# The first norm's weights turned ahead of x, the table load moved to the start, and two splits of block one on GpSimd

## The chip, the cores and the metric

The kernel runs on one core of a Trainium2 chip. The metric is device time in microseconds (us), the median of several runs. Five engines work from queues of their own and meet at semaphores: TensorE (PE) multiplies, VectorE (DVE), ScalarE (ACT) and GpSimd (POOL) work on elements, and SyncE (SP) issues most DMAs.

## What is computed

One inference step of a trunk for two request groups with the same weights, 256 prompt positions and 8 sample positions, so T = 264 columns of width 2048. The first layer has windowed attention beside a short convolution, the second a chunked gating mixer; each has a squared-ReLU MLP. What matters here is the very first sublayer: a root-mean-square norm whose result goes through one combined input projection.

```python
def rmsnorm(x, g):
    xf = x.astype(jnp.float32)
    y = xf * lax.rsqrt(jnp.mean(xf * xf, axis=-1, keepdims=True) + EPS)
    return (y * g.astype(jnp.float32)).astype(x.dtype)
...
hp = rmsnorm(xp, g_mix_pre[i])
hs = rmsnorm(xs, g_mix_pre[i])
...
q, k, v, gate_b, gate_c, h_conv = split_even(h @ w_in)
```

## The kernel before

x stands with its 2048 channels on 16 tiles of 128 partitions and its 264 positions along each row. The 16 tiles are taken in 8 pairs (PAIRS, pair c is tiles 2c and 2c + 1; x3 stands for the copy of pair 3).

**Two halves of every operand.** Products have nearly the precision of full fp32, by three matmuls for each: an operand is split into a rounded part (hi) and the rest (lo), and hi·hi, hi·lo and lo·hi are summed in PSUM. ScalarE writes hhi = x·g rounded (hi_pair, L690) and whi, the weights rounded (w_hi, L648). VectorE writes hlo = x·g − hhi (lo_tile, L1108) and wlo = raw − whi (w_lo, L1073). The factor of the norm, one over the root, is not needed for the products: it is applied to the product when that is taken from PSUM.

**Blocks and quarters.** The projection's columns come in blocks of 256; n counts blocks, from 0 to 17 for this projection (the change's title calls the first, n = 0, block one). A block needs all 16 row tiles of the weights, in four quarters of 4 tiles (NQ, QK). Raw weights land in raw, four places of 1 MB: places 0 and 1 hold the two halves of block 0, places 2 and 3 those of block 1, and so on. There is one whi and one wlo of 16 tiles; the split of quarter q of block n + 1 waits until TensorE has used quarter q of block n (w_used). On TensorE, quarter (L1615 to L1617) waits for w_lo_ready to have reached 4n + q + 1, then issues 24 matmuls, for 4 tiles, 2 column halves and 3 products; during block 0 it waits for each hlo pair as well (h_ready).

**How the start runs.** SP issues the first half of x, the sample rows, the first half of block 0's weights, the second half of x, the second half of the weights and block 1's (load, load_x). ScalarE's queue issues the four norm weights (g_rows, 32 rows each) and two more. TensorE turns x by transposes (turn_x, L1715 and L1717) into PSUM; VectorE copies each turned pair to x (L1162). The norm weights, all 128 rows, are turned behind the first three pairs of x (L1725), and ScalarE copies them to gains (L724), which every hhi and hlo reads. Pairs 5 and 6 are turned behind quarter 0 of block 0, pair 7 behind quarter 1.

**What sets the order.** Each engine's queue is written by hand, and an engine works strictly through it. VectorE's loop has for each c: copy x of pair c, hlo of pair c − 2, wlo of quarter c − 2 while that is under 4; then hlo of the last pair, then the first two wlo of block 1. ScalarE's has for each c: hhi of pair c, whi of quarter c, squares of pair c − 1 (square_x, L699, into sq, which has two buffers), and at the end the splits of block 1 (next_hi). GpSimd sums the squares (sum_squares, L532 and L535): a buffer of sq is free for ScalarE when GpSimd has added it. It folds the two halves of the sum (L525), then makes masks. TensorE takes the mean (statistic, L1687) behind quarter 0 of block 1; ScalarE's root and VectorE's three steps make the factor, which the rotation of block 0 needs (L1300 to L1302), and behind that rotation stand the wlo of block 2 on VectorE.

Of the kernel before, what the change touches and what calls it, by code (L numbers as in the profile page):

```python
# [31 lines left out]
P = 128  # L32
# [53 lines left out]
def build(nc, io):  # L86
    ctx = ExitStack()
    with ctx:
# [139 lines left out]
        x_in = [sem(f"x_in{i}") for i in range(5)]  # L228
        g_in = sem("g_in")
# [278 lines left out]
        def _(pool):  # L508
# [50 lines left out]

            sum_squares(acc_pre, SQ_X0)  # L560
# [64 lines left out]
        def _(act):  # L625
# [89 lines left out]
            for n, name in enumerate(["g_mix_pre", "g_mix_post", "g_ffn_pre", "g_ffn_post"]):  # L715
                act.dma_start(g_rows[32 * n:32 * n + 32, 0, :],
                              io[name].rearrange("l (c p) -> (l c) p", p=P)).then_inc(g_in, 16)
# [4 lines left out]
            act.wait_ge(const_ready, 3)  # L722
            act.wait_ge(g_turned, 1)
            act.activation(gains[:, :, :].rearrange("p a b -> p (a b)"), ps[:, 0, 0:P], ACT.Copy).then_inc(g_ready, 1)  # L724
            act.wait_ge(g_ready, 1)
            for c in range(PAIRS):
                act.wait_ge(x_ready, c + 1)
                hi_pair(0, c)
                if c < NQ:
                    w_hi(0, 0, c)  # L730
                if c:
                    square_x(0, c - 1)
            square_x(0, PAIRS - 1)
# [324 lines left out]
        def _(dve):  # L1058
# [100 lines left out]
            for c in range(PAIRS + 1):  # L1159
                if c < PAIRS:  # L1160
                    dve.wait_ge(x_turned, c + 1)
                    dve.tensor_copy(x[:, 2 * c:2 * c + 2, :], ps[:, 2 + 2 * (c % 3):4 + 2 * (c % 3), 0:T]  # L1162
                                    ).then_inc(x_ready, 1)
                if c >= 2:
                    lo_pair(0, c - 2)
                if 2 <= c < 2 + NQ:
                    w_lo(0, 0, c - 2)
            lo_pair(0, PAIRS - 1)
            next_lo(0, 0, (0, 1))
# [433 lines left out]
        def _(pe):  # L1603
# [117 lines left out]
            pe.wait_ge(const_ready, 2)  # L1721
            for c in range(3):
                turn_x(c)
            pe.wait_ge(g_in, 16 * 4)
            pe.transpose(ps[:, 0, 0:P], g_rows[:, 0, :], ident[:, :]).then_inc(g_turned, 1)  # L1725
            turn_x(3)
            turn_x(4)
            for q in range(NQ):
# [15 lines left out]
            def even_task(n, q):  # L1744

                if (n, q) == (1, 0):
                    pe.wait_ge(sums_ready, ST_X0 + 1)
                    pe.wait_ge(g_ready, 2)
                    statistic(acc_pre)
                if (n, q) == (1, 1):  # L1750
# [327 lines left out]
```

## Time and profile before

| | |
|---|---|
| median of 3 runs | 2172.39 us (2170.96 to 2174.66) |
| profiled execution | 2173.65 us, span 2171.9 us |
| TensorE busy | 2139.7 us, 99% of the span |
| VectorE, ScalarE, GpSimd busy | 1284.2, 984.7, 211.0 us |
| granted TensorE clock, mean | 0.997 |

How to read it: the span goes from the first to the last instruction. A row of a timeline gives the start, the time taken, the engine, the line of the kernel, the operation with output and inputs, their shapes, how many equal instructions are merged, and in brackets the idle time before with what ended it. Merged instructions overlap a little, so the time of two is less than twice the time of one. An instruction counts as busy from its start to its end, whatever holds it up in between.

### The profile page before, as it was taken

To read this page: it belongs to the slowest core of one execution; us is meant where nothing else is said; L and a number is where in the kernel's file an instruction comes from. 1 tells how busy PE (TensorE), PEld (TensorE's weight loads), DVE (VectorE), ACT (ScalarE), POOL (GpSimd) and SP (SyncE) were. 2 spreads that over 40 slices of the span, in tenths; PEclk is the share of its full clock that TensorE was granted. 3 is DMA by queue.
4 is the path that set the end of the run, shared out by engine and by line. 5 is a ranking of instruction groups with operands and counts; after the bars stand their busy time and mean duration, and the time that the engine had idled before them with its cause. 6 is when DMAs were issued, how large, how long until landed. Compare 5 with 4: busy or idle time off the path is not lost.

```text
span 2171.9 us, 42899 instructions
## 1 busy us (share of the span) xinstructions
PE 2139.7 (99%) x17667; PEld 2122.5 (98%) x17667; DVE 1284.2 (59%) x1453; ACT 984.7 (45%) x1229; POOL 211.0 (10%) x162
## 2 busy tenths in 40 slices
PE   7999999999999999999999999999999999999998
PEld 6999999999999999999999999999999999999998
DVE  6566757654554455455576675575455545546777
ACT  5544545443443344344455564444344434434443
POOL 3001212000000000011223201200000000000111
PEclk9999999999999999999999999999999999999999
DMA  7753455555555665565546555655555556556552
GB/s 223 231 190 129 156 174 175 173 176 186 182 180 187 196 187 177 182 186 176 189 141 210 161 172 176 193 155 176 188 179 180 187 177 186 178 183 185 175 182 90
DMA packets 380792, 386.99 MB, mean 178 GB/s; under 512 B 6820, under 2 KB 378588, under 8 KB 380574
## 3 DMA queue, kind: packets, MB, share of 16 engines
q1 hardware_dynamic: 374610, 379.96, 56.6%
q10 hardware_dynamic: 6100, 5.87, 0.8%
q8 instruction: 60, 0.98, 0.2%
q14 instruction: 22, 0.18, 0.0%
HBM read 380.10 MB, written 5.71 MB: 178 GB/s over the span
## 4 chain that ended last, share of the span: by engine, by line
PE 93%; DVE 4%; POOL 1%; ACT 1%; issue 0%; DMA 0%; DVEq 0%; SPq 0%; POOLq 0%; ACTq 0%
PE ps L1615 30%; PE ps L1617 29%; PE ps L1616 29%; DVE hlo L1108 1%; PE ps L1660 1%; PE ps L1661 1%; PE ps L1671 1%; DVE wlo L1073 1%; POOL acc_pre L535 1%; DVE region L1360 0%; PE ps L2017 0%; ACT whi L648 0%; DVE xlo L1081 0%; PE ps L1863 0%; PE ps L1849 0%
## 5 line engine op out<-in xcount | busy, mean ns | idle before, releaser
L1073 DVE TENSOR_TENSOR wlo<-raw,whi 128x1024 fp32r<-128x1024 f32 x688 | 867.6, 1266 | 717.4 <-ACT whi L648 716.2
L648 ACT ACTIVATE whi<-raw 128x1024 fp32r<-128x1024 f32 x688 | 727.5, 1060 | 1014.8 <-PE ps L1617 1011.1
L1615 PE MATMUL ps<-hhi,whi 128*128 128x264 f32 x2944 | 842.6, 286 | 6.9 <-DVE hlo L1108 4.2
L1616 PE MATMUL ps<-hlo,whi 128*128 128x264 f32 x2944 | 835.1, 284 | 0.0
L1617 PE MATMUL ps<-hhi,wlo 128*128 128x264 f32 x2944 | 835.0, 284 | 0.0
L1615 PE MATMUL ps<-ahi,whi 128*128 128x264 f32 x2528 | 717.2, 284 | 0.4 <-DVE wlo L1073 0.4
L1616 PE MATMUL ps<-alo,whi 128*128 128x264 f32 x2528 | 715.4, 283 | 0.0
L1617 PE MATMUL ps<-ahi,wlo 128*128 128x264 f32 x2528 | 715.4, 283 | 0.0
L1615 PEld LDWEIGHTS ps<-hhi,whi 128*128 128x128 f32 x2944 | 555.5, 189 | 13.2 <-issue 6.5
L1617 PEld LDWEIGHTS ps<-hhi,wlo 128*128 128x128 f32 x2944 | 555.3, 189 | 0.0
L1616 PEld LDWEIGHTS ps<-hlo,whi 128*128 128x128 f32 x2944 | 555.1, 189 | 0.1
L1615 PEld LDWEIGHTS ps<-ahi,whi 128*128 128x128 f32 x2528 | 475.3, 188 | 1.1 <-DVE wlo L1073 0.6
L1617 PEld LDWEIGHTS ps<-ahi,wlo 128*128 128x128 f32 x2528 | 475.3, 188 | 0.0
L1616 PEld LDWEIGHTS ps<-alo,whi 128*128 128x128 f32 x2528 | 474.9, 188 | 0.0
L532 POOL COPY acc_pre<-sq 128x528 f32<-128x528 f32 x5 | 5.1, 1013 | 761.7 <-ACT sq L915 716.4
L535 POOL TENSOR_TENSOR acc_pre<-acc_pre,sq 128x528 f32<-128x528 f32 x35 | 52.2, 1490 | 155.6 <-ACT sq L915 140.3
L1326 DVE TENSOR_TENSOR y<-y,ps 128x528 f32 (+1 forms) x62 | 43.7, 704 | 39.2 <-PE ps L1617 39.1
L1411 DVE TENSOR_SCALAR region<-ps 128x528 f32<-128x528 f32 x64 | 45.3, 708 | 34.7 <-PE ps L1617 33.7
L535 POOL TENSOR_TENSOR acc_post<-acc_post,sq 128x528 f32<-128x528 f32 x24 | 40.6, 1692 | 213.5 <-ACT sq L682 213.5
L690 ACT ACTIVATE hhi<-x,gains 128x264 fp32r<-128x264 f32 x64 | 29.8, 508 | 42.7 <-DVE x L1137 33.4
L1415 DVE TENSOR_TENSOR alo<-region,ahi 128x528 f32 (+1 forms) x64 | 45.3, 708 | 5.0 <-ACT ahi L897 5.0
L896 ACT ACTIVATE region<-region 128x528 f32<-128x528 f32 x64 | 40.4, 632 | 9.2 <-DVE region L1411 9.2
(243 smaller groups left out, 1080.3 us busy)
## 6 DMA issues: line engine op xcount, KB each, us to landing
raw<-in_w_ffn_up_dram SPq DMA_DIRECT2D x128, 1024.0 KB, 5.6
raw<-in_w_ffn_down_dram SPq DMA_DIRECT2D x128, 1024.0 KB, 5.3
raw<-in_w_in_even_dram SPq DMA_DIRECT2D x36, 1024.0 KB, 5.1
raw<-in_w_in_cmlp_dram SPq DMA_DIRECT2D x32, 1024.0 KB, 5.5
raw<-in_w_out_even_dram SPq DMA_DIRECT2D x16, 1024.0 KB, 5.3
raw<-in_w_out_cmlp_dram SPq DMA_DIRECT2D x16, 1024.0 KB, 5.2
region<-in_x_prompt_dram SPq DMA_DIRECT2D x4, 512.0 KB, 7.9
out_y_prompt_dram<-region SPq DMA_DIRECT2D x7, 256.0 KB
```

The costliest lines, as they stand in the source:

```text
L535: pool.tensor_tensor(acc[:, :, :], acc[:, :, :], sq[:, s % 2], ALU.add).then_inc(sq_used, 1)
L648: act.activation(whi[:, QK * q:QK * q + QK, :], raw[:, 2 * par + q // 2, k, :], ACT.Copy).then_inc(w_hi_ready, 1)
L690: ins = act.activation(hhi[:, t, :], x[:, t, :], ACT.Copy, scale=gains[:, G_PRE[k], t:t + 1])
L896: act.activation(asq[:, :, :], relu[:, :, :], ACT.Square).then_inc(asq_ready, 1)
L1073: dve.tensor_tensor(wlo[:, QK * q:QK * q + QK, :], raw[:, 2 * par + q // 2, k, :], whi[:, QK * q:QK * q + QK, :].bitcast(F32), ALU.subtrac ...
L1108: ins = dve.scalar_tensor_tensor(out=hlo[:, t, :], in0=x[:, t, :], scalar=gains[:, G_PRE[k], t:t + 1], in1=hhi[:, t, :].bitcast(F32), op0= ...
L1326: dve.tensor_tensor(dst, dst, pair(par), ALU.add).then_inc(taken, 1)
L1411: dve.tensor_scalar(relu[:, :, :], pair(par), 0.0, None, ALU.max).then_inc(taken, 1)
L1415: dve.tensor_tensor(alo[:, bass.ds(4 * i + 2 * par, 2), :], asq[:, :, :], ahi[:, bass.ds(4 * i + 2 * par, 2), :].bitcast(F32), ALU.subtrac ...
L1615: pe.matmul(out, whi[:, k, cols], hi[:, k, ::-1], start=(k == 0), stop=False)
L1616: pe.matmul(out, whi[:, k, cols], lo[:, k, ::-1], start=False, stop=False)
L1617: mm = pe.matmul(out, wlo[:, k, cols], hi[:, k, ::-1], start=False, stop=(k == CH - 1))
```

## The change

Four things change, all in what runs in the first 50 us.

- TensorE turns the 32 rows of g_mix_pre alone, as its first instruction, behind a semaphore of their own (g_first). The transpose of all 128 rows stays behind pair 2 of x, but goes to another PSUM bank. ScalarE copies 32 columns of gains first, and the other 96 behind whi of quarter 0. TensorE's block 0 waits for that second copy, since both banks are those of block 0's result.
- ScalarE has one activation on a single column (small) ahead of the wait for the gains; the load of its function table goes with it.
- GpSimd makes wlo of quarters 2 and 3 of block 0, ahead of its sums of squares. VectorE makes those of 0 and 1 alone, and waits until all four are there before it goes on to block 1.
- ScalarE squares pair c − 4 instead of pair c − 1 in its loop, and the last four pairs behind it. TensorE takes the mean behind quarter 1 of block 1 instead of quarter 0, and turns the sinks behind quarter 0 instead of 1.

```diff
--- before.py
+++ after.py
@@ -226,6 +226,7 @@
         w_used = sem("w_used")
         taken = sem("taken")
         x_in = [sem(f"x_in{i}") for i in range(5)]
+        g_first = sem("g_first")
         g_in = sem("g_in")
         l_in = sem("l_in")
         sinks_in = sem("sinks_in")
@@ -557,6 +558,14 @@
                     wait_added(pool, k, PAIRS - 1)
                     pool.memset(y[:, :, :], 0.0).then_inc(y_zero, 1)
 
+            for q in (2, 3):
+                half = raw[:, q // 2, QK * (q % 2):QK * (q % 2) + QK, :]
+                rows_ = slice(QK * q, QK * q + QK)
+                pool.wait_ge(w_hi_ready, q + 1)
+                if q == 2:
+                    pool.wait_ge(w_lo_ready, 2)
+                pool.tensor_tensor(wlo[:, rows_, :], half, whi[:, rows_, :].bitcast(F32), ALU.subtract
+                                   ).then_inc(w_lo_ready, 1)
             sum_squares(acc_pre, SQ_X0)
 
             pool.wait_ge(x_ready, PAIRS)
@@ -714,23 +723,29 @@
 
             for n, name in enumerate(["g_mix_pre", "g_mix_post", "g_ffn_pre", "g_ffn_post"]):
                 act.dma_start(g_rows[32 * n:32 * n + 32, 0, :],
-                              io[name].rearrange("l (c p) -> (l c) p", p=P)).then_inc(g_in, 16)
+                              io[name].rearrange("l (c p) -> (l c) p", p=P)).then_inc(g_in if n else g_first, 16)
             act.dma_start(state_tok[0:2 * NB, :], io["state_conv"][0].rearrange("b r n -> (b r) n")
                           ).then_inc(state_in, 16)
             act.dma_start(sinks[:, :], io["attn_sinks"][0].partition_broadcast(P)).then_inc(sinks_in, 16)
 
             act.wait_ge(const_ready, 3)
+            act.activation(small[:, 42:43], eps_col, ACT.Copy)
+            all_gains = gains[:, :, :].rearrange("p a b -> p (a b)")
             act.wait_ge(g_turned, 1)
-            act.activation(gains[:, :, :].rearrange("p a b -> p (a b)"), ps[:, 0, 0:P], ACT.Copy).then_inc(g_ready, 1)
+            act.activation(all_gains[:, 0:32], ps[:, 0, 0:32], ACT.Copy).then_inc(g_ready, 1)
             act.wait_ge(g_ready, 1)
             for c in range(PAIRS):
                 act.wait_ge(x_ready, c + 1)
                 hi_pair(0, c)
                 if c < NQ:
                     w_hi(0, 0, c)
-                if c:
-                    square_x(0, c - 1)
-            square_x(0, PAIRS - 1)
+                if c == 0:
+                    act.wait_ge(g_turned, 2)
+                    act.activation(all_gains[:, 32:], ps[:, 1, 32:P], ACT.Copy).then_inc(g_ready, 1)
+                if c >= 4:
+                    square_x(0, c - 4)
+            for c in range(PAIRS - 4, PAIRS):
+                square_x(0, c)
             next_hi(0, 0, (0, 1))
             act.wait_ge(state_turned, 1)
             act.activation(lnw[:, :], ps[:, 7, 0:2 * CH + 3 * CONVT], ACT.Copy).then_inc(g_ready, 1)
@@ -1163,9 +1178,10 @@
                                     ).then_inc(x_ready, 1)
                 if c >= 2:
                     lo_pair(0, c - 2)
-                if 2 <= c < 2 + NQ:
+                if 2 <= c < 4:
                     w_lo(0, 0, c - 2)
             lo_pair(0, PAIRS - 1)
+            dve.wait_ge(w_lo_ready, 4)
             next_lo(0, 0, (0, 1))
 
             dve.wait_ge(sinks_in, 16)
@@ -1719,12 +1735,15 @@
 
 
             pe.wait_ge(const_ready, 2)
+            pe.wait_ge(g_first, 16)
+            pe.transpose(ps[:, 0, 0:32], g_rows[0:32, 0, :], ident[0:32, 0:32]).then_inc(g_turned, 1)
             for c in range(3):
                 turn_x(c)
-            pe.wait_ge(g_in, 16 * 4)
-            pe.transpose(ps[:, 0, 0:P], g_rows[:, 0, :], ident[:, :]).then_inc(g_turned, 1)
+            pe.wait_ge(g_in, 16 * 3)
+            pe.transpose(ps[:, 1, 0:P], g_rows[:, 0, :], ident[:, :]).then_inc(g_turned, 1)
             turn_x(3)
             turn_x(4)
+            pe.wait_ge(g_ready, 2)
             for q in range(NQ):
                 if q == NQ - 1:
 
@@ -1743,11 +1762,11 @@
 
             def even_task(n, q):
 
+                if (n, q) == (1, 1):
+                    pe.wait_ge(sums_ready, ST_X0 + 1)
+                    pe.wait_ge(g_ready, 3)
+                    statistic(acc_pre)
                 if (n, q) == (1, 0):
-                    pe.wait_ge(sums_ready, ST_X0 + 1)
-                    pe.wait_ge(g_ready, 2)
-                    statistic(acc_pre)
-                if (n, q) == (1, 1):
                     pe.wait_ge(sink_ready, 1)
                     pe.transpose(ps[:, 5, 0:P], sink_r[:, :], ident[:, :]).then_inc(sink_turned, 1)
                 if (n, q) == (N_CONV, 1):
```

ScalarE, the start of its queue before, from the last DMA issue on. sq are the squares, the names in brackets are the semaphores waited for.

```order
L720 DMA sinks<-in_attn_sinks_dram 128x16
L724 ACT_TABLE_LOAD [waits g_turned]
L724 ACTIVATE gains<-ps 128x128 [waits const_ready]
L690 ACTIVATE hhi<-x,gains 128x264 [waits x_ready,g_ready]
L690 ACTIVATE hhi<-x,gains 128x264
L648 ACTIVATE whi<-raw 128x4x256 [waits raw_loaded0]
L690 ACTIVATE hhi<-x,gains 128x264 [waits x_ready]
L690 ACTIVATE hhi<-x,gains 128x264
L648 ACTIVATE whi<-raw 128x4x256
L699 ACTIVATE sq<-x 128x528
L690 ACTIVATE hhi<-x,gains 128x264 [waits x_ready]
L690 ACTIVATE hhi<-x,gains 128x264
```
And now:

```order
L732 ACT_TABLE_LOAD
L732 ACTIVATE small<-small 128x1 [waits const_ready]
L735 ACTIVATE gains<-ps 128x32 [waits g_turned]
L699 ACTIVATE hhi<-x,gains 128x264 [waits x_ready,g_ready]
L699 ACTIVATE hhi<-x,gains 128x264
L657 ACTIVATE whi<-raw 128x4x256 [waits raw_loaded0]
L744 ACTIVATE gains<-ps 128x96 [waits g_turned]
L699 ACTIVATE hhi<-x,gains 128x264 [waits x_ready]
L699 ACTIVATE hhi<-x,gains 128x264
L657 ACTIVATE whi<-raw 128x4x256
L699 ACTIVATE hhi<-x,gains 128x264 [waits x_ready]
L699 ACTIVATE hhi<-x,gains 128x264
```
The table load no longer waits for the turned weights, and no squares stand between the pairs here; the first now follow hhi of pair 4.

GpSimd, behind the constants, before:

```order
L520 MEMSET mean_w 128x128
L521 MEMSET small 128x1
L532 COPY acc_pre<-sq 128x528 [waits sq_ready]
L535 TENSOR_TENSOR acc_pre<-acc_pre,sq 128x528 [waits sq_used,sq_ready] x7
L525 TENSOR_TENSOR acc_pre<-acc_pre 128x264 [waits sq_used]
```
And now:

```order
L522 MEMSET small 128x1
L567 TENSOR_TENSOR wlo<-raw,whi 128x4x256 [waits w_lo_ready,w_hi_ready]
L567 TENSOR_TENSOR wlo<-raw,whi 128x4x256 [waits w_hi_ready]
L533 COPY acc_pre<-sq 128x528 [waits sq_ready]
L536 TENSOR_TENSOR acc_pre<-acc_pre,sq 128x528 [waits sq_used,sq_ready] x7
L526 TENSOR_TENSOR acc_pre<-acc_pre 128x264 [waits sq_used]
```
Two splits stand ahead of the eight instructions that sum the squares.

VectorE, from the second wlo of block 0 on, before:

```order
L1073 TENSOR_TENSOR wlo<-raw,whi 128x4x256 [waits w_hi_ready]
L1162 COPY x<-ps 128x528 [waits x_turned]
L1108 SCALAR_TENSOR_TENSOR hlo<-x,gains,hhi 128x264 [waits h_hi_ready]
L1108 SCALAR_TENSOR_TENSOR hlo<-x,gains,hhi 128x264
L1073 TENSOR_TENSOR wlo<-raw,whi 128x4x256 [waits w_hi_ready]
L1162 COPY x<-ps 128x528 [waits x_turned]
L1108 SCALAR_TENSOR_TENSOR hlo<-x,gains,hhi 128x264 [waits h_hi_ready]
L1108 SCALAR_TENSOR_TENSOR hlo<-x,gains,hhi 128x264
L1073 TENSOR_TENSOR wlo<-raw,whi 128x4x256 [waits w_hi_ready]
L1162 COPY x<-ps 128x528 [waits x_turned]
L1108 SCALAR_TENSOR_TENSOR hlo<-x,gains,hhi 128x264 [waits h_hi_ready]
L1108 SCALAR_TENSOR_TENSOR hlo<-x,gains,hhi 128x264
```
And now:

```order
L1088 TENSOR_TENSOR wlo<-raw,whi 128x4x256 [waits w_hi_ready]
L1177 COPY x<-ps 128x528 [waits x_turned]
L1123 SCALAR_TENSOR_TENSOR hlo<-x,gains,hhi 128x264 [waits h_hi_ready]
L1123 SCALAR_TENSOR_TENSOR hlo<-x,gains,hhi 128x264
L1177 COPY x<-ps 128x528 [waits x_turned]
L1123 SCALAR_TENSOR_TENSOR hlo<-x,gains,hhi 128x264 [waits h_hi_ready]
L1123 SCALAR_TENSOR_TENSOR hlo<-x,gains,hhi 128x264
L1177 COPY x<-ps 128x528 [waits x_turned]
L1123 SCALAR_TENSOR_TENSOR hlo<-x,gains,hhi 128x264 [waits h_hi_ready]
L1123 SCALAR_TENSOR_TENSOR hlo<-x,gains,hhi 128x264
```
Behind hlo of pair 2 stands the copy of pair 5 (its wait is for TensorE's turn), with no wlo between.

## Rows read from the trace of the kernel before

**Rows 1.** The page: busy time of TensorE, its weight loads, and the others.

```profile
PE 2139.7 (99%) x17667; PEld 2122.5 (98%) x17667; DVE 1284.2 (59%) x1453; ACT 984.7 (45%) x1229; POOL 211.0 (10%) x162
```

**Rows 2.** Busy time by stretch: length, then PE, PEld, DVE, ACT, POOL, clock.

```profile
16.25:19.88 3.63, 3.59 (x16) 3.59 (x17) 3.63 (x6) 3.63 (x8) 1.04 (x2) 1.00 1.10 342
35.00:173.00 138.00, 138.00 (x1151) 136.52 (x1151) 85.55 (x114) 72.72 (x107) 13.99 (x16) 1.00 0.64 198
```

**Rows 3.** TensorE's waits, 0 to 35.5 us: total, times, longest.

```profile
PE ps L1715 <- DMA region<-in_x_prompt_dram: 7.2, 3, 5.2
PE ps L1615 <- DVE hlo L1108: 4.2, 4, 1.6
```

**Rows 4.** Timeline of TensorE, 13 to 41 us.

```profile
13.85 0.69 PE L1715 MATMUL ps<-ident,region 128*128 128x128 f32 x2 [0.56 <-DMA region<-in_x_prompt_dram]
14.47 0.38 PE L1717 MATMUL ps<-ident,region 8*128 8x8 f32 x2
16.29 0.59 PE L1615 MATMUL ps<-hhi,whi 128*128 128x264 f32 x1 [1.45 <-DVE wlo L1073]
...
20.91 0.60 PE L1715 MATMUL ps<-ident,region 128*128 128x128 f32 x4
...
21.65 0.65 PE L1715 MATMUL ps<-ident,region 128*128 128x128 f32 x4
...
34.94 0.36 PE L1615 MATMUL ps<-hhi,whi 128*128 128x264 f32 x1 [0.50 <-DVE hlo L1108]
...
40.80 0.61 PE L1687 MATMUL ps<-acc_pre,mean_w 128*128 128x264 f32 x2
```

**Rows 5.** DMA issues with time to landing (last column), and SyncE's queue.

```profile
region<-in_g_mix_pre_dram ACTq DMA_DIRECT2D x1, 16.0 KB, 3.1
...
raw<-in_w_in_even_dram SPq DMA_DIRECT2D x1, 1024.0 KB, 9.1
...
raw<-in_w_in_even_dram SPq DMA_DIRECT2D x1, 1024.0 KB, 12.7
...
2.15 0.41 SPq L421 DMA_DIRECT2D raw<-in_w_in_even_dram  x1
...
4.28 0.51 SPq L421 DMA_DIRECT2D raw<-in_w_in_even_dram  x1
```

**Rows 6.** Timeline of ScalarE, 11 to 18 us.

```profile
11.50 1.28 ACT L724 ACT_TABLE_LOAD   x1 [11.50 <-PE ps L1725]
...
13.11 0.92 ACT L690 ACTIVATE hhi<-x,gains 128x264 fp32r<-128x264 f32 x2
13.93 1.04 ACT L648 ACTIVATE whi<-raw 128x1024 fp32r<-128x1024 f32 x1
...
16.64 0.63 ACT L699 ACTIVATE sq<-x 128x528 f32<-128x528 f32 x1
```

**Rows 7.** Timeline of VectorE, 8 to 48 us.

```profile
8.34 0.71 DVE L1162 COPY x<-ps 128x528 f32<-128x528 f32 x1 [8.34 <-PE ps L1717]
...
14.06 0.90 DVE L1108 SCALAR_TENSOR_TENSOR hlo<-x,gains,hhi 128x264 fp32r<-128x264 f32 x2 [2.31 <-ACT hhi L690]
15.01 1.23 DVE L1073 TENSOR_TENSOR wlo<-raw,whi 128x1024 fp32r<-128x1024 f32 x1
...
25.64 2.32 DVE L1073 TENSOR_TENSOR wlo<-raw,whi 128x1024 fp32r<-128x1024 f32 x1
...
29.92 6.17 DVE L1108 SCALAR_TENSOR_TENSOR hlo<-x,gains,hhi 128x264 fp32r<-128x264 f32 x6
...
46.52 1.22 DVE L1073 TENSOR_TENSOR wlo<-raw,whi 128x1024 fp32r<-128x1024 f32 x1
```

**Rows 8.** Timeline of GpSimd, 17 to 35 us, and one row by forms.

```profile
17.33 0.81 POOL L532 COPY acc_pre<-sq 128x528 f32<-128x528 f32 x1 [15.60 <-ACT sq L699]
19.65 1.32 POOL L535 TENSOR_TENSOR acc_pre<-acc_pre,sq 128x528 f32<-128x528 f32 x1 [1.51 <-ACT sq L699]
...
30.15 4.36 POOL L535 TENSOR_TENSOR acc_pre<-acc_pre,sq 128x528 f32<-128x528 f32 x3 [3.27 <-ACT sq L699]
...
L535 POOL TENSOR_TENSOR acc_post<-acc_post,sq 128x528 f32<-128x528 f32 x24 | 40.6, 1692 | 213.5 <-ACT sq L682 213.5
```

## What the change was predicted to do, before it was run

> **What bounds the kernel now.** Read the page's engine line first (x0 to x7 are the pairs of x, hhi and hlo their two halves, whi and wlo those of the weights): TensorE is busy for 99% of the span [rows 1]. The stretches come next: from 35 us to 173 us TensorE has no idle time, 1151 matmuls in 138 us, 0.12 us each [rows 2]. So an edit among the first instructions can win only what TensorE loses before that unbroken stretch. That is the question for the third view: TensorE's waits in the first 35.5 us. It waits 4.2 us in all for VectorE's hlo, and 1.45 us for wlo ahead of its first matmul at 16.29 [rows 3, 4]. The last such wait ends at 34.94. After it come the last 24 matmuls of block 0 and 24 of block 1, then the mean of the squares at 40.80 [rows 4]; 40.80 less 24 x 0.12 puts block 1's start at 37.9. This is the mark of the sum: **an edit is worth what it moves TensorE's unbroken run, less any new hole in it.**
>
> Why is VectorE late? Its six hlo at 29.92 take 6.17 us, where two take 0.90 when nothing disturbs them, and beside them GpSimd adds squares, three in 4.36 us [rows 7, 8]. Read together: an hlo that meets an add ends some 0.3 us after the add does, then the next add starts. One hlo per add, 1.45 us a step instead of 0.45.
>
> **The change, part by part.**
>
> *Table load and gains first.* Before, ScalarE waits until 11.50 for the turned gains, then loads its table, 1.28 us [rows 6]. Now the load stands right behind the DMA issues, and g_mix_pre lands 3.1 us after its issue, first on its queue [rows 5], ahead of the x that TensorE waits for until 5.2 [rows 3]. So neither the extra transpose nor the early copies cost anything: that DMA wait hides them. If g_mix_pre came after x, each us would delay the first turns by one. The first hhi pair (0.92 us [rows 6]) can start at about 9.1, behind the first copy of x (8.34 + 0.71 [rows 7]), instead of at 13.11. The split behind it can't follow at once: the first weights are issued at 2.15 and take 9.1 us [rows 5], so whi quarter 0 runs 11.25 to 12.3 (1.04 us [rows 6]), 2.7 us sooner than before. Copying the other 96 gains behind it takes under 0.3 us.
>
> *First matmuls.* TensorE also has the fifth turn ahead of quarter 0, and that waits for the second half of x until 13.85 and ends at 14.85 [rows 4]. VectorE has hlo pair 0 and wlo quarter 0 by 13.7 (free from 14.06 - 2.31 = 11.75, two hlo 0.8, one wlo 1.2 [rows 7], whi quarter 0 at 12.3), then x3 and hlo pair 1 by 15.05. So quarter 0 starts at 14.9 instead of 16.29. In the trace the first 16 matmuls take 0.227 us each (3.63 us [rows 2]), the pace of the 1.2 GHz level, although the clock column, which holds no record so early, reads 1.00; later ones take 0.12, the 2.4 GHz level. I let all 24 go at the slow pace, since the rise came at 19.9 in this run: 14.9 + 24 x 0.22 = 20.2. The bound below is 14.9 + 16 x 0.22 + 8 x 0.12 = 19.4; a rise after the next turns costs about 0.8 us more.
>
> *What VectorE gains is lost in its queue.* Without wlo quarters 2 and 3 it is through with hlo pair 2 at 17.6. But next in its queue is the copy of x5, which needs turn 5, and turn 5 stands behind quarter 0 on TensorE: 20.2 + 0.74 (a turn, 20.91 to 21.65 [rows 4]) = 20.95. VectorE idles 3.3 us, and hlo pair 3, ready to run, waits behind that copy until 21.6.
>
> *GpSimd's two splits.* Quarter 2 needs the second half of the weights, issued at 4.28 and landed 12.7 us later [rows 5], so whi 2 is ready at 18.05. No row shows a GpSimd split of 1024 columns. The nearest are an add of 528 columns, undisturbed at 1.32 us, and the same beside VectorE's work, 1.69 us [rows 8]. Scaled by columns: 2.56 and 3.28; with some fixed part in the 1.32, nearer 2.24, which I take since the first split falls into VectorE's idle time. So the splits run 18.1 to 20.35 and 20.4 to 22.65. Below zero isn't excluded for the kernel, since VectorE is freed of 1.2 us each; for hlo pair 3 it is: the second split is under way when it comes.
>
> Here the contact of VectorE and GpSimd bites: an hlo next to a GpSimd instruction waits until that ends [rows 7, 8], so pair 3 ends at 23.9; if the two engines didn't meet, it would end at 22.4, and that is rival one. The Trainium skill (SBUF — State Buffer, section "SBUF: two separate sides") has a rule that speaks against this edit: VectorE and GpSimd take a shared port pair as an exclusive lock for a whole instruction, against VectorE's instructions with two SBUF inputs. By that rule pair 3 would end as in the forecast, and the six hlo in 6.17 us agree with it.
>
> *The chain from there*, each step by the prices above: pair 3 at 22.95 and 23.9 (behind the split and the 0.81 us copy of squares [rows 8]); the 12 matmuls that need it 1.45, to 25.35; turn 7, 26.1; copy of x7 (0.7 [rows 7]), 26.8; hhi pair 7, 27.7; only then the squares of pair 3 (0.63 [rows 6]), because they now come three pairs later, 28.3. GpSimd has drained its earlier squares by 27.4 and has to wait for these. Then add 3 ends 29.8, add 4 31.25, add 5 32.7, one hlo of pairs 6 and 7 slipping in behind each; pair 7 ends at 33.0 and block 0 at 34.5, 3.4 us sooner than 37.9.
>
> *But block 1 isn't ready.* Squares of pair 7 need add 5 for their buffer, 33.35; whi of block 1 follows, 34.35. Add 7 has just begun, 34.3 to 35.6, and VectorE's wlo waits for it: 35.6 + 1.1 = 36.75. Block 1 starts there: **37.9 - 36.75 = 1.15 us won.**
>
> *The mean moved one quarter later.* Sums are ready at 37.5, so TensorE wouldn't have waited at the old place either. Behind the mean stand the root, the factors, block 0's rotation and then block 2's first wlo: before, from 40.80 to 47.74 (46.52 + 1.22), 6.9 us [rows 4, 7], and TensorE came to block 2 at 37.9 + 12.1 = 50.0, 96 matmuls in 11.55 and about 0.55 for the mean and the sinks' transpose. Now the mean is at 36.75 + 5.9 = 42.65, wlo at 49.55, TensorE there at 48.85: **a new hole of 0.7 us.** Nothing further is tight: from there each quarter has 2.9 us of matmuls against a split of 1.2.
>
> Sum: -1.15 + 0.7 = -0.45 us. The profiled execution is 2173.65 us (span 2171.9) and becomes 2173.2; against the median of the runs, 2172.39, which lies 1.26 lower, **2171.9 us**.
>
> **Rivals.**
> 1. *GpSimd doesn't stand in VectorE's way* (or its splits are so short that they end before x5). Against it: six hlo in 6.17 us. For it: the first split does fall into idle time. Then pair 3 ends at 22.4, x7's squares chain ends 1 us sooner and adds go at 1.32: add 5 at 31.5, whi 33.1, wlo 34.3. Block 1 starts at 34.35, 3.55 won, 0.7 lost at block 2: 2169.5 us.
> 2. *Slower: the GpSimd split is dear.* Both splits lie in a row ahead of pair 3, so each us of a split costs two. At 3.28 us each the second ends at 24.75, block 1 starts at 38.85: 0.95 lost and 0.7 more at block 2, 2174.0 us. It decides the sign from a split of 2.46 us. To be slower by over 0.2% it would take 4.6 us, 3.5 times the add of half the size.
> 3. *All removals count in full*: first matmul 1.45 sooner, and the two splits (1.23, and 2.32 where one met GpSimd [rows 7]) off VectorE: 5.0 us, 2167.4 us. Against it: VectorE's queue stops at x5 as worked out, and block 1's weights wait for ScalarE and GpSimd.
> 4. *The early start isn't taken*, because the clock rises later than before: quarter 0 and the turns behind it all at the slow pace. About 0.8 us on the chain: 2172.7 us.
>
> **How the numbers follow.** A measurement of this kernel tells about 0.2% from no change, 4.3 us; the runs before spread over 3.7 us. Chances: forecast 0.50, rival 1 0.17, rival 2 0.17 (0.04 of it with splits so dear that it passes 0.2%), rival 3 0.06, rival 4 0.10. Faster by over 0.2%: rival 3 and a little of rival 1, 0.08. Slower: the dear end of rival 2 and a little chance in the median, 0.06. Within 0.2%: 0.86. The range goes from rival 1 less 1 us for the median's own scatter, 2168.5, to rival 2 plus 1, 2175.0; it leaves out rival 3 and the dear end.
>
> **What would show each step.** Table load before 6 us on ScalarE and gains' first copy before x is copied. First whi at 11.25, held by the load of raw; first matmul near 14.9. On VectorE an idle stretch of some 3 us ahead of the copy of x5. GpSimd's two splits at 18.1, of 2.2 us each, and an hlo that ends just behind the second. GpSimd idle before the squares of pair 3. Block 1's first wlo ending with TensorE waiting for it between blocks 0 and 1; a second wait of under 1 us at block 2. The forecast is wrong if the splits take 3 us or more, if hlo pairs run at 0.4 us beside GpSimd, or if block 1 starts without waiting for wlo.

## The result

The changed kernel takes 2176.03 us (median of 15 runs, 2172.66 to 2177.81) against 2172.3 before: a ratio of 1.0015, 95% interval 1.0008 to 1.0022. It is slower, by 3.7 us, and the range forecast ended at 2175.0. In a later group of runs the same kernel gave 1.0016 (1.0007 to 1.0026). One of the eleven runs of hoist, further down, took 3005.72 us at a mean granted clock of 0.655, and its ratio leaves that run out.

The profiled execution took 2176.03 us, 2.38 more than that of before. The whole difference arises in the first 53 us: block 2's first quarter ends 2.39 us later than before, and every later quarter stands 2.4 us later too.

**The part the forecast followed.** The start went as worked out. ScalarE first (columns as in [rows 6]), which answers to those rows:

```profile
4.03 1.28 ACT L732 ACT_TABLE_LOAD   x1 [4.03 <-issue]
...
9.66 0.92 ACT L699 ACTIVATE hhi<-x,gains 128x264 fp32r<-128x264 f32 x2 [3.92 <-DVE x L1177]
11.89 1.06 ACT L657 ACTIVATE whi<-raw 128x1024 fp32r<-128x1024 f32 x1 [1.31 <-DMA raw<-in_w_in_even_dram]
```

The table is there by 5.3, hhi follows the first copy of x, and whi waits for the weights' landing. TensorE, as in [rows 4]: the second half of x, with its wait, and then what ends the wait ahead of block 1 and of block 2.

```profile
14.53 0.69 PE L1731 MATMUL ps<-ident,region 128*128 128x128 f32 x2 [0.60 <-DMA region<-in_x_prompt_dram]
...
37.69 0.39 PE L1631 MATMUL ps<-hhi,whi 128*128 128x264 f32 x1 [3.28 <-DVE wlo L1088]
...
52.33 0.36 PE L1631 MATMUL ps<-hhi,whi 128*128 128x264 f32 x1 [0.70 <-DVE wlo L1088]
```

Block 0 ended at 34.24 instead of 37.91, 3.7 us sooner, but block 1 starts at 37.69, 0.2 us sooner than before. VectorE and GpSimd, against [rows 7, 8], show why:

```profile
20.73 0.71 DVE L1177 COPY x<-ps 128x528 f32<-128x528 f32 x1 [2.54 <-PE ps L1733]
21.35 3.21 DVE L1123 SCALAR_TENSOR_TENSOR hlo<-x,gains,hhi 128x264 fp32r<-128x264 f32 x2
...
35.38 3.95 DVE L1088 TENSOR_TENSOR wlo<-raw,whi 128x1024 fp32r<-128x1024 f32 x2 [2.90 <-ACT whi L657]
```

```profile
18.77 4.73 POOL L567 TENSOR_TENSOR wlo<-raw,whi 128x1024 fp32r<-128x1024 f32 x2 [17.05 <-ACT whi L657]
23.44 0.83 POOL L533 COPY acc_pre<-sq 128x528 f32<-128x528 f32 x1
24.42 1.30 POOL L536 TENSOR_TENSOR acc_pre<-acc_pre,sq 128x528 f32<-128x528 f32 x1
26.74 1.32 POOL L536 TENSOR_TENSOR acc_pre<-acc_pre,sq 128x528 f32<-128x528 f32 x1 [1.02 <-ACT sq L708]
29.30 7.25 POOL L536 TENSOR_TENSOR acc_pre<-acc_pre,sq 128x528 f32<-128x528 f32 x5 [1.24 <-ACT sq L708]
```

VectorE idles 2.54 us for the copy of x5; two hlo beside a GpSimd split and a copy take 3.21 us instead of 0.90; GpSimd idles twice for squares; and VectorE, done with its last hlo, idles 2.90 us for block 1's whi, which on ScalarE stands behind all eight squares. That whi begins at 34.24, where before the change it began at 32.17 (first the row of now, then that of before):

```profile
34.24 1.99 ACT L657 ACTIVATE whi<-raw 128x1024 fp32r<-128x1024 f32 x2
...
32.17 1.99 ACT L648 ACTIVATE whi<-raw 128x1024 fp32r<-128x1024 f32 x2
```

**The part it left out.** TensorE's clock. Stretches from block 1's start to its end (length, busy time by engine, then the granted clock, the third number from the end):

```profile
37.69:39.07 1.38, 1.38 (x11) 1.38 (x12) 1.38 (x1) 1.36 (x2) 1.23 (x3) 1.00 0.00 0
39.07:42.48 3.41, 3.41 (x18) 3.41 (x17) 2.92 (x5) 0.62 (x1) 3.10 (x5) 0.50 0.59 191
42.48:51.46 8.98, 8.98 (x74) 8.87 (x73) 4.61 (x9) 5.48 (x8) 0.51 (x3) 1.00 0.51 163
```

TensorE stood idle from 34.24 to 37.69. Shortly after it resumed, the clock fell to 0.50, the 1.2 GHz level, for 3.41 us, in which it gave 18 matmuls, where it gives 28 at 0.12 us each. Block 1 takes 13.77 us instead of 12.10, 1.67 more; the 12.10 of before lie between the first matmuls of its blocks 1 and 2:

```profile
37.91 0.28 PE L1615 MATMUL ps<-hhi,whi 128*128 128x264 f32 x1
...
50.01 0.28 PE L1615 MATMUL ps<-hhi,whi 128*128 128x264 f32 x1
```

With 0.87 us of new wait at block 2 (TensorE came at 51.46, wlo at 52.3) and the 0.2 us won, that is 2.32 of the 2.38 us.

### The profile page after: what moved, and what is told of

Read it like the earlier page. It is cut to its first block, busy times and chain, and to the rows that moved or that the text cites. A ratio compares the mean times of both kernels' runs of the same rounds, so it can differ in the third digit from the quotient of the medians.

```text
span 2174.3 us, 42904 instructions
## 1 busy us (share of the span) xinstructions
PE 2141.7 (98%) x17668; PEld 2124.2 (98%) x17668; DVE 1280.6 (59%) x1451; ACT 984.7 (45%) x1231; POOL 214.3 (10%) x164
## 4 chain that ended last, share of the span: by engine, by line
PE 93%; DVE 3%; POOL 1%; ACT 1%; DMA 1%; issue 0%; SPq 0%; ACTq 0%; DVEq 0%; POOLq 0%
PE ps L1631 30%; PE ps L1633 29%; PE ps L1632 29%; POOL acc_pre L536 1%; PE ps L1676 1%; PE ps L1677 1%; PE ps L1687 1%; DVE wlo L1088 1%; DMA region<-in_x_prompt_dram 1%; DVE hlo L1123 0%; DVE region L1376 0%; PE ps L2036 0%; DVE xlo L1096 0%; PE ps L1882 0%; PE ps L1868 0%
```

## Experiments

Twelve runs, in three groups of four; each group ran on one chip, which differs from group to group. Ratios are against the kernel before in the same rounds. In the table, from the profile of each, x is the landing of the second half of x (the second half of block 0's weights, next on that queue, lands 3.1 to 3.2 us behind it in every kernel), and half speed the stretches at a clock of 0.50 behind 20 us, without the last 5 to 6.5 us of the span, which go at 0.50 in every kernel. Block 1's length has in it whatever TensorE waits for inside it.

| kernel | x | first product | block 0 ends | block 1 starts | block 1 takes | block 2 starts | half speed, us | ratio (interval) |
|---|---|---|---|---|---|---|---|---|
| before | 13.8 | 16.29 | 37.91 | 37.91 | 12.10 | 50.01 | 6.8 at 173 | |
| after | 14.5 | 15.46 | 34.24 | 37.69 | 13.77 | 52.33 | 3.4 at 39, 6.8 at 176 | 1.0015 (1.0008 to 1.0022) |
| fill | 13.7 | 14.68 | 33.41 | 36.90 | 12.20 | 49.97 | 6.8 at 174 | 1.0003 (0.9994 to 1.0012) |
| mean_back | 13.8 | 14.73 | 33.51 | 36.98 | 13.76 | 50.74 | 3.4 at 38, 6.8 at 174 | 1.0004 (0.9995 to 1.0013) |
| hoist | 13.9 | 14.90 | 33.63 | 37.08 | 13.73 | 50.81 | 3.4 at 37 | 1.0007 (0.9997 to 1.0016) |
| early_hi | 14.0 | 14.94 | 33.78 | 33.78 | 12.76 | 47.40 | 3.4 at 173 | 0.9987 (0.9978 to 0.9996) |
| after_again | 14.6 | 15.57 | 34.38 | 37.83 | 13.56 | 52.26 | 3.4 at 37, 3.4 at 177 | 1.0016 (1.0007 to 1.0026) |
| early_hoist | 15.5 | 16.48 | 35.19 | 35.19 | 12.77 | 48.36 | 3.4 at 173 | 0.9991 (0.9982 to 1.0) |
| splits_back | 14.9 | 15.87 | 35.79 | 36.50 | 12.21 | 49.58 | none | 0.9999 (0.999 to 1.0008) |
| hole | 14.7 | 16.65 | 38.28 | 41.78 | 13.76 | 55.54 | 3.4 at 43, 6.8 at 179 | 1.0025 (1.0015 to 1.0036) |
| gains_only | 14.2 | 15.17 | 35.53 | 35.53 | 12.10 | 47.63 | 3.4 at 28, 3.4 at 172 | 0.9994 (0.9985 to 1.0003) |
| squares_back | 14.9 | 15.90 | 37.96 | 37.96 | 12.09 | 50.92 | 3.4 at 175 | 1.0004 (0.9995 to 1.0013) |
| fill_hoist | 14.6 | 15.53 | 34.37 | 37.88 | 12.19 | 50.07 | 6.8 at 174 | 0.9999 (0.999 to 1.0008) |
| cured | 14.2 | 15.19 | 33.92 | 33.92 | 12.90 | 47.09 | 6.8 at 171 | 0.9989 (0.998 to 0.9998) |

### Is it the clock? The wait filled, and the wait alone

The theory: TensorE's long wait ahead of block 1 lets its clock fall. The rival: the clock is no part of it, GpSimd and VectorE just hinder each other. Two kernels go at it from both sides. In the first, TensorE works through the wait:

```diff
+            for i in range(24):
+                pe.matmul(ps[:, 2 + i % 2, 0:T][:, ::-1], hhi[:, 0, 0:P], hhi[:, i % QK, ::-1], start=True, stop=True)
             for n in range(1, N_EOUT):
```

> The changed kernel with 24 matmuls more on TensorE between blocks 0 and 1, on operands that stand ready (2.9 us of work at 0.12 us each; their result is overwritten, so the output is the reference's). They lie in the 3.3 us that TensorE waits there for block 1's first wlo. Clock theory: the wait itself lets TensorE's clock fall to the 1.2 GHz level from 39.1 to 42.5 us, and block 1's first quarter took 4.27 us instead of 2.89; with the wait filled the clock stays up, block 1 starts at the same 37.6, its first quarter takes 2.9 us, and the time is 1.4 to 1.7 us less than the changed kernel's 2176.0, about 2174.4, with less scatter between runs. Rival (the loss lies in GpSimd and VectorE hindering each other, and the clock is no part of it): nothing changes, 2176.0.

Measured: 2172.31 us, 1.0003. TensorE's rows, the filling and block 1's start, and then two stretches inside block 1:

```profile
33.41 3.08 PE L1887 MATMUL ps<-hhi 128*128 128x264 f32 x24
36.90 0.39 PE L1631 MATMUL ps<-hhi,whi 128*128 128x264 f32 x1 [0.40 <-DVE wlo L1088]
```

```profile
36.90:39.79 2.89, 2.89 (x24) 2.89 (x25) 2.89 (x4) 1.95 (x2) 2.60 (x4) 1.00 0.03 4
39.89:49.10 9.21, 9.21 (x77) 9.09 (x75) 5.93 (x11) 5.48 (x8) 2.15 (x6) 1.00 0.69 227
```

Block 1 still waits for wlo until 36.90, yet the clock stays at 1.00, the first quarter takes 2.89 us and the block 12.20, 1.57 less than in the changed kernel. Work that nobody needs made block 1 shorter. The median fell by 2.1 us more than expected; block 1's start, 0.8 us sooner than in the first result by an earlier landing, is part of that. By the ratios alone the two kernels' intervals (up to 1.0012, and from 1.0007) still overlap a little, so the case for the clock rests on the traces. In the second kernel the code is that of before, with one instruction more on VectorE, so that TensorE waits without any part of the change:

```diff
             lo_pair(0, PAIRS - 1)
+            step(dve.tensor_tensor(y[:, 0:14, :], x[:, 0:14, :], x[:, 0:14, :], ALU.add))
             next_lo(0, 0, (0, 1))
```

> The kernel before with one more instruction on VectorE between its last hlo and block 1's first wlo: a sum of 14 tiles of x into a place that is written later (3.85 us by 1.04 ns an element; the output is the reference's). It makes TensorE wait some 3.3 us between blocks 0 and 1, with all else as before the change. Clock theory: the wait alone brings the fall, block 1's first quarter takes 4.3 to 4.6 us instead of 2.9, and the time is 3.3 + 1.6 us above that of before, 2177.0. Rival (the clock falls for another reason in the changed kernel): first quarter 2.9 us, 3.3 above before, 2175.4.

Measured: 2179.05 us (median of 8 runs), 1.0025 (1.0015 to 1.0036), so some 5.4 us by the ratio (6.6 by the medians), where block 1's later start alone explains 3.9 (41.78 instead of 37.91); in the trace block 2 starts 5.5 us later (55.54 instead of 50.01). TensorE's wait, and the stretch behind it:

```profile
41.78 0.39 PE L1616 MATMUL ps<-hhi,whi 128*128 128x264 f32 x1 [3.34 <-DVE wlo L1073]
```

```profile
42.64:46.05 3.41, 3.41 (x18) 3.41 (x17) 3.03 (x5) 0.00 (x0) 2.01 (x3) 0.50 0.57 180
```

The same fall, the same length, block 1 in 13.76. In all five traces in which TensorE waited some 3.3 us ahead of block 1, the clock fell there; in none of the others did it fall there. The rival, that the clock is no part of the loss, is out. The Trainium skill (TensorE: Matmul & The Clock Gate, section "HAM oscillation — how this bites in real kernels") describes this: a wait between two bursts of matmuls can bring the clock down, and then the next burst begins at half speed. The traces here agree on the fall, with a clock of 0.50 and 1.67 us lost in block 1. They differ from it in where it starts: in three of the five (after, mean_back, hole) block 1's first 0.9 to 1.4 us still go at 1.00, and only in the other two has the fall begun when block 1 starts.

The kernel itself was run once more beside the others of the second group:

> The changed kernel once more, on the chip and in the rounds of the others, so that they can be set against it. Clock theory: block 1 starts after a wait of some 3 us, its first quarter takes 4.3 to 4.6 us, 2.9 without the fall, and block 2 waits 0.9 us; the runs lie some 1.6 us or more above those with the wait filled (2172.3), so 2174 to 2176. How much of the first result was a late landing of x (0.5 us in its profile) shows in the first matmul: 15.46 there, 14.7 to 14.9 in the other kernels of this change.

Measured: 2176.21 us, 1.0016, a little above the 2174 to 2176 expected, with the fall again, and x again landing late (14.6).

### The wait at block 2

The late mean was the theory here; two ways to take it away. One undoes the move:

```diff
-                if (n, q) == (1, 1):
+                if (n, q) == (1, 0):
                     pe.wait_ge(sums_ready, ST_X0 + 1)
...
-                if (n, q) == (1, 0):
+                if (n, q) == (1, 1):
                     pe.wait_ge(sink_ready, 1)
```

> The changed kernel with the mean taken behind quarter 0 of block 1 again, as before the change, and the sinks turned behind quarter 1. Late-mean theory: the 0.95 us that TensorE waits at block 2 for wlo goes, since root, factors and rotation start 3 us sooner; the sums are ready at 38.3, TensorE comes to the mean at 41.9, so no wait replaces it: 2175.1 us. The fall of the clock at 39 us stays. Rival (the wait at block 2 has another cause, such as block 2's weights): wait and time stay, 2176.0.

The other leaves the mean late and takes block 2's first split out from behind it on both engines:

```diff
             next_hi(0, 0, (2, 3))
+            next_hi(0, 1, (0,))
             root(ST_X0, ps_stat, tmp[:, :])
...
                 for q in range(NQ if n else 0):
-                    next_hi(n // 2, n % 2, (q,))
+                    if (n, q) != (1, 0):
+                        next_hi(n // 2, n % 2, (q,))
...
             next_lo(0, 0, (2, 3))
+            next_lo(0, 1, (0,))
             step(rsqrt(rs_pre[:, :], ST_X0, ps_stat, tmp[:, :]))
...
                 for q in range(NQ - 1 if n else 0):
-                    next_lo(n // 2, par, (q,))
+                    if (n, q) != (1, 0):
+                        next_lo(n // 2, par, (q,))
```

> The changed kernel, mean left where the change put it, but block 2's first quarter of weights is split ahead of the root on ScalarE and ahead of the factors on VectorE. Late-mean theory: only VectorE's queue order makes block 2 wait (wlo behind the rotation, the rotation behind the mean); now wlo is there by 46 us, so the 0.95 us go, 2175.1 us; what is left of the chain is that the rotation frees the PSUM banks, at 51.0, when TensorE comes at 51.5. Rival: the time stays at 2176.0.

Measured: 2173.77 us (1.0004) and 2172.94 us (1.0007). In both traces block 2 starts at the moment block 1 ends (50.74, 50.81): the wait was the late mean's, by way of VectorE's queue. Both kept the wait ahead of block 1 and its fall:

```profile
37.86:41.27 3.41, 3.41 (x18) 3.41 (x18) 3.41 (x5) 1.11 (x1) 3.11 (x4) 0.50 0.42 117
```

The medians fell by more than the 0.9 us expected. In these two x landed 0.6 and 0.7 us sooner than in the first result, and the number of later stretches at half speed varies from run to run; which part came from what, the medians don't tell.

Both cures without touching the wait itself:

> The changed kernel with TensorE's wait ahead of block 1 filled by 24 matmuls, and block 2's first quarter split early. It takes away the clock's fall and the wait at block 2, and leaves the wait ahead of block 1 as it is. If these are the whole loss, what is left is the forecast's own term, block 1 starting about 1 us sooner than before: 2171.3 us. Rival (something else costs as well): 2172.3 or more.

Measured: 2172.39 us, 0.9999 (0.999 to 1.0008), 1 us over the forecast. By the number alone that is the rival's value. Its trace says more: with x landing at 14.6, and the weights behind it at 17.7, block 1 starts at 37.88, where the kernel before has 37.91, and block 2 at 50.07 against 50.01. So up to block 2 the fall and the wait are the whole loss, and what the early start wins is used up by the late landing of that run. Another 0.6 us arise at 1273 us, where TensorE waits 0.43 us for ScalarE, as it does at 1287 in fill and in no kernel without the 24 matmuls; why isn't known.

### Where block 1's wait comes from

Three kernels undo one part each. Splits back on VectorE (GpSimd's loop and VectorE's last wait go, and VectorE's loop again has):

```diff
-                if 2 <= c < 4:
+                if 2 <= c < 2 + NQ:
                     w_lo(0, 0, c - 2)
```

> The changed kernel with all four splits of block 0 on VectorE again; gains first, late squares and late mean stay. GpSimd theory (its splits are in the way of hlo pair 3 by 1.5 us and push its sums back): hlo of pair 3 ends at about 22.4 instead of 24, the squares of pair 3 and the adds come 1 us sooner, block 1 starts at about 35.8 instead of 37, the wait ahead of it shrinks to some 2.5 us. Without a fall of the clock 2171.3, with one 2172.9. Rival (the splits are off VectorE's path, so GpSimd does help): block 0 ends and block 1 starts later than in the changed kernel, 2175 or more.

Measured: 2172.43 us, 0.9999. Although x landed 0.4 us later than in the changed kernel, block 1 starts 1.2 us sooner, at 36.50, while block 0 ends 1.5 us later; the wait between them shrinks from 3.45 to 0.7 us and the clock stays up. GpSimd's splits do make block 0 faster, and block 1 later: without them hlo of pair 3 ends at 22.57 instead of 24.56, and the squares and sums behind it come sooner.

Squares one pair behind again:

```diff
-                if c >= 4:
-                    square_x(0, c - 4)
-            for c in range(PAIRS - 4, PAIRS):
-                square_x(0, c)
+                if c:
+                    square_x(0, c - 1)
+            square_x(0, PAIRS - 1)
```

> The changed kernel with squares one pair behind again; GpSimd's splits, gains first and late mean stay. Theory (the late squares starve GpSimd, which idled 1.0 us and 1.2 us between its adds at 25.7 and 28.1 us, and so hold back the last square and block 1's whi): the adds run without gaps from 24.3, add 5 ends near 31.6 instead of 33.7, block 1 starts at 35.6 instead of 37 to 37.8, with a wait of about 1 us and no fall: 2172. Rival (ScalarE then waits for a free buffer ahead of hhi, since the splits hold GpSimd until 23.5, and hlo comes later than the late squares let it): block 0 ends later than 34.4 and the time is 2175 or more.

Measured: 2172.92 us, 1.0004. Both sides saw half of it. GpSimd adds without a gap, but ScalarE waits for a buffer ahead of the fifth hhi:

```profile
24.80 10.35 POOL L536 TENSOR_TENSOR acc_pre<-acc_pre,sq 128x528 f32<-128x528 f32 x7
```

```profile
24.69 0.64 ACT L708 ACTIVATE sq<-x 128x528 f32<-128x528 f32 x1 [3.31 <-POOL acc_pre L533]
```

So block 0 ends late, at 37.96 (the rival's point), and block 1 follows without a wait and without a fall (the theory's); the late mean's wait at block 2, 0.87 us, stays. The late squares are there to free ScalarE of the 3.31 us, and they do.

The gains and the table alone, all else as before:

> The first part of the change alone: gains and table load first, nothing else moved (VectorE makes all four splits, squares one pair behind, mean behind quarter 0). Early-start theory: it carries the change's gain by itself; quarter 0 begins near 15 instead of 16.3, each step of the hlo chain comes 1.0 to 1.4 us sooner, and VectorE is the bound to the end, so that TensorE has no long wait ahead of block 1 and the clock doesn't fall: 1.2 us under the kernel before, about 2171.0. Rival (hlo alternates with GpSimd's adds, so the early start is given back): the time of before, 2172.3.

Measured: 2171.36 us, 0.9994 (0.9985 to 1.0003): no worse than before, likely a little better, though the interval has 1 in it. In the trace block 1 starts at 35.53, 2.4 us sooner than before, twice what was expected; but the profiled execution is the fastest of its eleven runs (2169.73), so the median one may have won less. One thing expected failed: within block 0 TensorE waited once, 2.33 us until 27.10, and there too the clock fell.

```profile
28.18:31.59 3.41, 3.41 (x18) 3.39 (x16) 3.41 (x5) 3.31 (x5) 2.31 (x2) 0.50 0.30 95
```

### Taking the wait away

ScalarE's order is the cheapest cure: block 1's first two whi ahead of the four squares that GpSimd paces.

```diff
+            next_hi(0, 0, (0, 1))
             for c in range(PAIRS - 4, PAIRS):
                 square_x(0, c)
-            next_hi(0, 0, (0, 1))
```

> The changed kernel with the first two splits of block 1 on ScalarE ahead of the last four squares instead of behind them. Theory (squares come three pairs later, GpSimd paces them, and block 1's whi stands behind them all): whi of block 1 at 31.1 instead of 36.2, VectorE's wlo of block 1 right behind its last hlo, so that TensorE waits under 1 us ahead of block 1 and the clock doesn't fall: 2.5 us for the wait and 1.4 us for the clock off 2176.0, about 2172.1; the wait at block 2 stays, or grows by up to 0.5 us because the sums come later. Rival (VectorE is the bound, held up by GpSimd): block 1 starts less than 1 us sooner, about 2175.

Measured: 2169.31 us, 0.9987 (0.9978 to 0.9996). ScalarE and VectorE:

```profile
28.66 1.99 ACT L657 ACTIVATE whi<-raw 128x1024 fp32r<-128x1024 f32 x2
```

```profile
30.89 3.48 DVE L1088 TENSOR_TENSOR wlo<-raw,whi 128x1024 fp32r<-128x1024 f32 x2
```

wlo of block 1 begins at 30.89 instead of 35.38, and block 1 follows block 0 at 33.78 without a wait. The gain is larger than expected. Block 1 starts 1.4 us earlier than was worked out (33.78 against 37.69 - 2.5 = 35.2), 0.5 us of it by the landing (x at 13.97, not 14.49), and the trace has 3.4 us of half speed near 173 where the changed kernel's has 6.8. The wait at block 2 stays, 0.69 in TensorE's row:

```profile
37.22 0.33 PE L1771 MATMUL ps<-ident,region 128*128 128x128 f32 x1 [0.39 <-DVE region L1190]
...
47.40 0.36 PE L1631 MATMUL ps<-hhi,whi 128*128 128x264 f32 x1 [0.69 <-DVE wlo L1088]
```

Together with the early split of block 2 (the edit of hoist):

> The changed kernel with both cures: block 1's first two splits ahead of the last four squares on ScalarE, and block 2's first quarter split ahead of root and factors. Theory (three separate terms: the wait ahead of block 1, the clock's fall behind it, the wait at block 2): block 1 follows block 0 at 33.8 without a wait as in the kernel with the first cure alone, and the 0.86 us at block 2 go as well: 2168.4 us, 3.6 below the kernel before. Rival (the wait at block 2 comes back as a wait for the rotation that frees the PSUM banks): 2169.3.

Measured: 2170.71 us, 0.9991 (0.9982 to 1.0). Block 2 starts 0.4 us behind block 1's end instead of 0.86, and no longer waits for wlo but, as the rival said, for the rotation that frees the PSUM banks:

```profile
48.36 0.39 PE L1635 MATMUL ps<-hhi,whi 128*128 128x264 f32 x1 [0.24 <-DVE y L1322]
```

In this run x landed at 15.5, 1.5 us later than for early_hi, and all of that passes to the first product (16.48). The comparison of medians therefore says nothing of the second cure; the trace does. And with the sinks' transpose moved behind quarter 2, since TensorE waited 0.39 us for it in early_hi:

> The changed kernel with block 1's first splits ahead of the last four squares, block 2's first quarter split early, and the sinks turned one quarter later still, since TensorE waited 0.4 us for them behind quarter 0 of block 1 once that came sooner. Theory: TensorE has no wait over 0.5 us between block 0's end and block 3; 4 us under the kernel before on the same chip, 2168.2, and 0.4 below the same without the last step. Rival (that wait returns at the mean, whose sums are late): as without it, 2168.6.

Measured: 2170.54 us, 0.9989 (0.998 to 0.9998). The sinks' wait is gone and the rival's came, at the mean:

```profile
40.38 0.71 PE L1707 MATMUL ps<-acc_pre,mean_w 128*128 128x264 f32 x2 [0.53 <-POOL acc_pre L526]
```

The last step won nothing. The three cured kernels can't be told apart by their medians; two of them are faster than the kernel before by intervals that end under 1, and the third's ends at 1.0; all three intervals lie below that of the changed kernel.

## Why the prediction was wrong

**What held.** The bound, and the mark of the sum: only what moves TensorE's unbroken run counts. Table and gains at no cost; whi held by its landing; VectorE's queue stopping at x5 (2.54 us idle, 3.3 forecast); an hlo that waits for a GpSimd instruction; GpSimd idle ahead of the squares of pair 3 (1.24 us); block 0's end (34.24, forecast 34.5); block 1 waiting for wlo behind GpSimd's seventh add; the new wait at block 2 (0.87, forecast 0.7). That the time stays within 0.2% held too.

**Terms mis-sized.** Block 1 was to start at 36.75 and started at 37.69, so 1.15 us won became 0.2. The 0.94 us come in by GpSimd's two splits, behind which stand the squares' sums, block 1's whi (34.24, forecast 33.35) and its wlo. The splits began at 18.77, not 18.1, since the weights for them landed later, and took 2.38 us each instead of 2.24, another 0.3 for the two. ScalarE's whi of quarter 2, which waits for that landing, in the changed kernel and in fill:

```profile
17.63 1.06 ACT L657 ACTIVATE whi<-raw 128x1024 fp32r<-128x1024 f32 x1 [1.98 <-DMA raw<-in_w_in_even_dram]
...
16.81 1.06 ACT L657 ACTIVATE whi<-raw 128x1024 fp32r<-128x1024 f32 x1 [1.89 <-DMA raw<-in_w_in_even_dram]
```

The second half of x, one place ahead on the same queue, landed as much later (14.49 against 13.80), and the first product came at 15.46, not 14.9; but that isn't what moved block 1. In fill VectorE copies x5 later than in the changed kernel (21.02 against 20.73), and yet its hlo of pair 3 ends 0.83 us sooner (23.73 against 24.56), some 1.1 us behind the end of the second split in both. In fill, mean_back and hoist, where x landed at 13.7 to 13.9 and these weights at 16.8 to 17.0 (17.6 in the changed kernel), block 1 starts at 36.90 to 37.08. The landing was taken from one execution as if it were a property of the kernel. Before the change nothing waited for it: there whi of quarter 2 began at 17.98, a microsecond behind the landing at 16.96.

**The step that failed.** "Block 1 starts there: 37.9 - 36.75 = 1.15 us won." The forecast had TensorE done with block 0 at 34.5 and idle until 36.75, and counted that idle time as harmless, because the start of block 1 is what matters. It was not harmless: behind it the clock fell for 3.41 us, 1.67 us in block 1. Of the clock the forecast asked only when it would rise at the start (rival 4; it rose at 18.6, in the trace of before at 19.9). It didn't ask what a new idle stretch in the middle of the run does. Nor need it have been longer than forecast: in gains_only a wait of 2.33 us, about the 2.25 of the forecast, was followed by a fall as well. An edit that finishes one block early, without having the next one ready, turns a short wait into a long one, and a long one has a price beyond its length. No rival named it, which is also why the range was too short at its upper end.

**What stays open.** The profiled executions differ by 2.38 us, the medians by 3.7. Around 171 to 179 us the profiles have a further stretch at half speed, of 3.4 or 6.8 us, or none, whatever the edit, each 3.4 us costing some 1.6 us of time; in the profile of before it is 6.8, as in that of the changed kernel:

```profile
173.49:180.30 6.81, 6.81 (x33) 6.81 (x33) 0.81 (x2) 1.03 (x5) 1.94 (x2) 0.50 0.55 178
```

Runs of one kernel therefore scatter in steps, those of before around 2170.6, 2172.2 and 2173.8 on the first group's chip. Part of the other 1.3 us can be read off. The changed kernel's profiled execution is its median run (mean granted clock 0.996); that of before lies 1.35 us above its median, at 0.997, where the median runs of before in the three groups have 0.998. So it is the median run of before that has less half speed than its profile, by my estimate from these clocks about one stretch of 3.4 us. Why the changed kernel's median run has the more of it, and whether its slowest runs, near 2177.7, have a longer fall behind the wait or more of the later ones, no trace here shows. What brings the later ones wasn't tried.

## What to carry to other kernels

Finishing a stage early is worth nothing until the next stage's operands are ready, and it can be worth less than nothing: ask of every idle stretch that an edit opens on TensorE how long it is and what the clock does behind it. When a helper engine takes over work, follow what waits behind that work on its own queue; here the squares' sums stood behind two splits and block 1's weights behind the squares, so that block 0 ended 3.7 us sooner while block 1's whi began 2.1 us later. Here the cure was order and not speed: two instructions put ahead of four on ScalarE turned 0.15% slower into 0.13% faster.

## What the runs showed of the hardware

The clock's fall behind a wait came in every trace with some 3.3 us of idle TensorE ahead of block 1, always for 3.41 us, and 24 matmuls without use kept it away. A fall of the same length followed a wait of 2.33 us inside block 0 in gains_only. The landing of x, of the same bytes by the same first instructions, came between 13.7 and 15.5 us, later in the second and third group than in the first, whichever kernel it was, and that of the weights behind it moved with it. Two hlo of VectorE took 3.21 us beside a GpSimd split and copy, 0.90 undisturbed. And half speed came near 171 to 179 us in executions in which TensorE shows no wait before it.
